# First pass of an eight-core attention block: order of the first loads, values by thirds of their columns, later rotary tables, reserved PSUM banks

### What is the reference?

```python
h = rms_norm(x, g_attn_norm)                       # x: (4, 4096, 2048)
proj = h @ w_in                                    # columns: q_lat 512, kv_lat 256, k_rope 64,
                                                   #          fq 1024, fk 1024, fv 1024, f_logit 8
q = rms_norm(q_lat, g_q_lat) @ w_uq                # MLA heads, rotary part rotated by cos, sin
kv = rms_norm(kv_lat, g_kv_lat) @ w_ukv
o_mla = block_attention(q_mla, k_mla, v_mla, ...)  # chunk mask, 8 heads
c = cumsum(log_sigmoid(f_logit + b_forget))
o_fox = block_attention(q_fox, k_fox, v_fox, ..., c)   # 8 heads
x = x + concat(rms_norm(o_mla), rms_norm(o_fox)) @ w_out
x = x + (silu(h2 @ w_gate) * (h2 @ w_up)) @ w_down     # h2 = rms_norm(x)
return rms_norm(x, g_final_norm)
```

### Which lines change?

The first two tiles of x are loaded whole, into places of their own (some of them in the space of weights that come later), by the same GpSimd queue as the weights, in the order: tile 0, first third of the value weights, tile 1, the other two thirds, the latent weights, the key weights; the query weights follow once their space is free. A value unit now makes one third of the columns of a block of 128 positions with one bank instead of all columns with three. The first two tiles run all values first, then latents and keys of each, then the queries of tile 0. The rotary tables are computed after the second tile has been prepared. In the later tiles too the values come first; the banks of a latent are left out of the round (`held`) until the third key or query unit behind it. The sum of squares is added up to a quarter on VectorE, so that one matmul for each chunk of four slices is left of four; the loads of the next tile are issued one to two steps of the weave ahead of their use.

```diff
-    w_vf = din("w_vf", [128, 16, 1032])
+    w_vf = din("w_vf", [3, 128, 16, 344])
...
-        k_wvf, wvf = A.alloc("wvf", [16, 1032], BF16)
+        k_wvf, wvf = A.alloc("wvf", [3, 16 * 344], BF16)
+        wvf = wvf.rearrange("p a (k c) -> p a k c", k=16)
...
+        def rope_tables():
+            tb0 = off_fq
...
+            for q in range(4):
+                dma("act", pos_i[q * 32:(q + 1) * 32, :], pos_d[q * 1024:(q + 1) * 1024].partition_broadcast(32), [], [(k_pi, q)], "pos")
...
+            act(cosT, t1, AF.Sin, [k_t1, k_hpib], [k_cos], bias=hpib, scale=-1.0)
...
+            act(sinT, t1, AF.Sin, [k_t1, k_hpib], [k_sin], bias=hpib, scale=-1.0)
+            act(kk_, pos_f, AF.Sign, [k_pf], [k_kk])
...
+            for ri, (tl, kt) in enumerate(((cosT, k_cos), (sinT, k_sin), (t1, k_t1))):
+                for q in range(4):
+                    dma("act", ROPE[ri][:, q * 1024:(q + 1) * 1024], tl[q * 32:(q + 1) * 32, :], [kt], [("ROPE", ri, q)], "rope")
...
+        xst = []
+        for c in range(4):
+            xst.append(A.at("xst%d" % c, [4, 512], F32, off_fq + 8192 * c))
+        for c in range(2):
+            xst.append((("xs", c), xs[:, c]))
+        for c in range(2):
+            xst.append(A.at("xst%d" % (4 + c), [4, 512], F32, off_ql + 8192 * c))
+        xst[4] = ((k_xs, 0), xs[:, 0])
+        xst[5] = ((k_xs, 1), xs[:, 1])
+
+        def x0_load(t):
+            for c in range(4):
+                k_, t_ = xst[4 * t + c]
+                dma("pool", t_, xT[t][:, c * 4:(c + 1) * 4], [], [k_], "xst%d" % (4 * t + c))
+
+        x0_load(0)
+        dma("pool", wvf[:, 0], w_vf[0], [], [(k_wvf, 0)], "wvf0")
+        x0_load(1)
+        for j in range(1, 3):
+            dma("pool", wvf[:, j], w_vf[j], [], [(k_wvf, j)], "wvf%d" % j)
         for i in range(4):
             dma("pool", wkl[:, i * 4:(i + 1) * 4], w_kl[:, i * 4:(i + 1) * 4], [], [(k_wkl, i)], "wkl%d" % i)
-        for i in range(4):
-            dma("pool", wvf[:, i * 4:(i + 1) * 4], w_vf[:, i * 4:(i + 1) * 4], [], [(k_wvf, i)], "wvf%d" % i)
         for h in range(8):
             dma("pool", wfk[:, h], w_fk[h], [], [(k_wfk, h)], "wfk%d" % h)
-        dma("pool", wql, w_ql, [], [k_wql], "wql")
-        for h in range(8):
-            dma("pool", wfq[:, h], w_fq[h], [], [(k_wfq, h)], "wfq%d" % h)
 
         bkc_ = [0]
 
+        held = set()
+
         def nbank():
+            while bkc_[0] % 7 in held:
+                bkc_[0] += 1
             b = bkc_[0] % 7
             bkc_[0] += 1
             return b
...
         def slot_of(t):
             return t if t < 2 else (t - 1) % 2
 
+        def xbuf(t, c):
+            if t < 2:
+                return xst[4 * t + c]
+            r = c % 2
+            return (k_xs, r), xs[:, r]
+
         def prep_load(t, c):
-            r = (t * 4 + c) % 2
-            dma("sp", xs[:, r], xT[t][:, c * 4:(c + 1) * 4], [], [(k_xs, r)], "xs%d" % r)
+            k_, t_ = xbuf(t, c)
+            dma("sp", t_, xT[t][:, c * 4:(c + 1) * 4], [], [k_], "xs%d" % (c % 2))
 
         def prep_vec(t, c):
-            r = (t * 4 + c) % 2
+            r = c % 2
             s = slot_of(t)
-            act(sq[:, r].rearrange("p a b -> p (a b)"), xs[:, r].rearrange("p a b -> p (a b)"), AF.Square, [(k_xs, r)], [(k_sq, r)])
+            kx, xv = xbuf(t, c)
             for kk in range(4):
                 k = c * 4 + kk
-                ts("dve", hT[:, s, k], xs[:, r, kk], gat[:, k:k + 1], None, ALU.mult, None, [(k_xs, r), k_gat], [(k_hT, s, k)])
+                ts("dve", hT[:, s, k], xv[:, kk], gat[:, k:k + 1], None, ALU.mult, None, [kx, k_gat], [(k_hT, s, k)])
+            xf = xv.rearrange("p a b -> p (a b)")
+            act(xf, xf, AF.Square, [kx], [kx])
+            x2 = xv.rearrange("p (a b) c -> p a b c", a=2)
+            tt("dve", x2[:, 0], x2[:, 0], x2[:, 1], ALU.add, [kx], [kx])
+            tt("dve", sq[:, r, 0], xv[:, 0], xv[:, 1], ALU.add, [kx], [(k_sq, r)])
 
         def prep_pe(t, c):
-            r = (t * 4 + c) % 2
+            r = c % 2
             s = slot_of(t)
-            for kk in range(4):
-                mm(banks[7][:, 0:512], onesb, sq[:, r, kk], c == 0 and kk == 0, c == 3 and kk == 3, [k_onesb, (k_sq, r)], [BK[7]])
+            mm(banks[7], onesb, sq[:, r, 0], c == 0, c == 3, [k_onesb, (k_sq, r)], [BK[7]])
             if c == 3:
-                act(rbc[:, s], banks[7][:, 0:512], AF.Ln, [BK[7], k_epsb], [(k_rbc, s)], bias=epsb, scale=1.0 / D)
+                act(rbc[:, s], banks[7], AF.Ln, [BK[7], k_epsb], [(k_rbc, s)], bias=epsb, scale=1.0 / D)
...
                 b = nbank()
                 bs.append(b)
+                if ch < nch - (nch % 2):
+                    held.add(b)
                 for k in range(16):
                     mm(banks[b][:, 0:512], w[:, k, ch * 128:(ch + 1) * 128], hT[:, s, k], k == 0, k == 15, [(k_hT, s, k), kws(k)], [BK[b]])
...
-        def u_V(t, blk):
+        def u_V(t, blk, j):
             s = slot_of(t)
             n = t * 4 + blk
-            bs = [nbank(), nbank(), nbank()]
+            b = nbank()
             for k in range(16):
-                for j in range(3):
-                    mm(banks[bs[j]][:, 0:344], hT[:, s, k, blk * 128:(blk + 1) * 128], wvf[:, k, j * 344:(j + 1) * 344], k == 0, k == 15,
-                       [(k_hT, s, k), (k_wvf, k // 4)], [BK[bs[j]]])
-            v = vc_[0] % 2
+                mm(banks[b][:, 0:344], hT[:, s, k, blk * 128:(blk + 1) * 128], wvf[:, j, k], k == 0, k == 15, [(k_hT, s, k), (k_wvf, j)], [BK[b]])
+            v = vc_[0] % 4
             vc_[0] += 1
             rs = rnat[:, s, blk:blk + 1]
-            act(vst[:, v, 0:344], banks[bs[0]][:, 0:344], AF.Identity, [BK[bs[0]], (k_rnat, s)], [(k_vst, v, 0)], scale=rs)
-            ts("dve", vst[:, v, 344:688], banks[bs[1]][:, 0:344], rs, None, ALU.mult, None, [BK[bs[1]], (k_rnat, s)], [(k_vst, v, 1)])
-            act(vst[:, v, 688:1024], banks[bs[2]][:, 0:336], AF.Identity, [BK[bs[2]], (k_rnat, s)], [(k_vst, v, 2)], scale=rs)
-            ts("dve", flog[:, n, :], banks[bs[2]][:, 336:344], rs, None, ALU.mult, None, [BK[bs[2]], (k_rnat, s)], [(k_flog, n)])
-            dma("sp", VF[n * 128:(n + 1) * 128, :], vst[:, v], [(k_vst, v, i) for i in range(3)], [("VF", n)], "vst%d" % v)
+            w = 344 if j < 2 else 336
+            if j == 1:
+                ts("dve", vst[:, v, 0:w], banks[b][:, 0:w], rs, None, ALU.mult, None, [BK[b], (k_rnat, s)], [(k_vst, v)])
+            else:
+                act(vst[:, v, 0:w], banks[b][:, 0:w], AF.Identity, [BK[b], (k_rnat, s)], [(k_vst, v)], scale=rs)
+            if j == 2:
+                ts("dve", flog[:, n, :], banks[b][:, 336:344], rs, None, ALU.mult, None, [BK[b], (k_rnat, s)], [(k_flog, n)])
+            dma("sp", VF[n * 128:(n + 1) * 128, j * 344:j * 344 + w], vst[:, v, 0:w], [(k_vst, v)], [("VF", n, j)], "vst%d" % v)
...
+        def kq_units(t):
+            st = {}
+            u = [lambda: st.__setitem__("kl", u_kl(t)), lambda: u_K(t, 0), lambda: u_kln(t, st["kl"])]
+            u += [lambda: u_K(t, 1), lambda: (u_K(t, 2), held.clear())]
+            u += [lambda h=h: u_K(t, h) for h in range(3, 8)]
+            return u
+
+        def own_units(t):
+            st = {}
+            u = [lambda: st.__setitem__("ql", u_ql(t)), lambda: u_Q(t, 0), lambda: u_qln(t, st["ql"])]
+            u += [lambda: u_Q(t, 1), lambda: (u_Q(t, 2), held.clear())]
+            u += [lambda h=h: u_Q(t, h) for h in range(3, 8)]
+            return u
+
         def tile_units(t):
-            own = t % 2 == 0
-            st = {}
-            u = [lambda: st.__setitem__("kl", u_kl(t)), lambda: u_V(t, 0), lambda: u_kln(t, st["kl"])]
-            u += [lambda b=b: u_V(t, b) for b in range(1, 4)]
-            u += [lambda h=h: u_K(t, h) for h in range(8)]
-            if own:
-                u += [lambda: st.__setitem__("ql", u_ql(t)), lambda: u_Q(t, 0), lambda: u_qln(t, st["ql"])]
-                u += [lambda h=h: u_Q(t, h) for h in range(1, 8)]
-            return u
+            u = [lambda b=b, j=j: u_V(t, b, j) for b in range(4) for j in range(3)]
+            return u + kq_units(t) + (own_units(t) if t % 2 == 0 else [])
 
         def prep_units(t):
-            u = []
-            for c in range(4):
-                u.append([lambda c=c: prep_load(t, c)])
-                u.append([lambda c=c: prep_vec(t, c)])
-                u.append([lambda c=c: prep_pe(t, c)])
-            return [x[0] for x in u] + [lambda: prep_nat(t)]
+            def both(*fs):
+                return lambda: [f(*a) for f, a in fs]
+            return [both((prep_load, (t, 0)), (prep_load, (t, 1))),
+                    both((prep_vec, (t, 0)), (prep_load, (t, 2))),
+                    both((prep_vec, (t, 1)), (prep_load, (t, 3)), (prep_pe, (t, 0))),
+                    both((prep_vec, (t, 2)), (prep_pe, (t, 1))),
+                    both((prep_vec, (t, 3)), (prep_pe, (t, 2))),
+                    both((prep_pe, (t, 3)),),
```

(101 more changed lines are left out.)

### What does the profiler show before the change?

One profiled execution on the slowest core, in us unless ns is written; L12 is line 12 of the kernel. 1 busy time (PEld: TensorE's weight loads), 2 busy tenths in 40 slices (PEclk: granted clock), 3 DMA queues, 4 the chain that ended last, 5 costly groups with the idle time before them and its releaser, 6 DMA issues.

```text
span 4178.6 us, 58928 instructions; the slowest of 8 cores (4153.3 to 4178.6 us)
## 1 busy us (share of the span) xinstructions
PE 3726.1 (89%) x21222; PEld 1838.7 (44%) x21222; DVE 1441.7 (35%) x2413; ACT 988.0 (24%) x1468; POOL 428.7 (10%) x513
## 2 busy tenths in 40 slices
PE   1788989895888888888999999999999999999998
PEld 0444444443555555555444444434444444443443
DVE  2122222222655553433553222333224232233324
ACT  1101111112766666666221000000002000000002
POOL 1000000004101021100000111111110111111110
PEclk8899999997999999999999999999999999999999
DMA  9312222226323248121487977755678956775562
GB/s 203 81 55 68 74 74 68 79 65 160 96 91 107 89 111 165 49 56 57 155 208 196 97 80 79 78 61 66 76 80 215 128 66 76 80 81 62 66 78 89
DMA packets 499354, 403.97 MB, mean 97 GB/s; under 512 B 396144, under 2 KB 448112, under 8 KB 485416
## 3 DMA queue, kind: packets, MB, share of 16 engines
q0 software_dynamic: 405936, 223.97, 39.7%
q1 hardware_dynamic: 91504, 174.10, 12.7%
q10 hardware_dynamic: 1632, 2.13, 0.2%
HBM read 469.83 MB, written 96.67 MB: 136 GB/s over the span
## 4 chain that ended last, share of the span: by engine, by line
PE 75%; DVE 11%; DMA 7%; issue 5%; ACT 2%; DVEq 0%; ACTq 0%; POOL 0%; SPq 0%; POOLq 0%
PE bank L290 74%; DVE arena L314 7%; DMA arena<-xT 2%; ACT arena L303 2%; DVE arena L311 2%; DMA arena<-w_gate 2%; DVE arena L322 1%; DMA s_ktm<-arena 1%; PE bank L293 1%; DMA arena<-pos 1%; DMA arena<-c_ones 1%; DVEq L134 0%; DVE arena L1056 0%; ACTq L287 0%; DMA s_cb<-arena 0%
## 5 line engine op out<-in xcount | busy, mean ns | idle before, releaser
L290 PE MATMUL bank<-arena 128*128 128x512 bf16 (+4 forms) x20708 | 3700.9, 337 | 379.2 <-ACT arena L303 154.5
L290 PEld LDWEIGHTS bank<-arena 128*128 128x128 bf16 (+1 forms) x20708 | 1810.4, 99 | 2254.9 <-issue 693.2
L303 ACT ACTIVATE arena<-bank 128x1024 bf16<-128x1024 f32 (+6 forms) x784 | 515.9, 667 | 2110.2 <-PE bank L290 1991.0
L314 DVE TENSOR_TENSOR arena<-bank,arena 128x512 f32<-128x512 f32 (+3 forms) x828 | 541.8, 660 | 536.7 <-PE bank L290 490.7
L314 DVE TENSOR_TENSOR arena<-arena,bank 128x512 bf16<-128x512 f32 x176 | 121.1, 688 | 1095.8 <-PE bank L290 1088.7
L303 ACT ACTIVATE arena<-bank,arena 128x512 bf16<-128x512 f32 (+3 forms) x456 | 282.1, 665 | 428.6 <-PE bank L290 426.4
L303 ACT ACTIVATE arena<-arena 128x2048 bf16<-128x2048 f32 (+5 forms) x174 | 165.9, 955 | 434.4 <-DMA arena<-xT 232.5
L322 DVE SCALAR_TENSOR_TENSOR arena<-bank,arena 128x512 f32<-128x512 f32 (+1 forms) x224 | 160.0, 732 | 207.2 <-PE bank L290 191.3
L314 DVE TENSOR_TENSOR arena<-arena 128x512 f32<-128x512 f32 (+7 forms) x281 | 175.8, 642 | 43.8 <-ACT arena L303 21.9
L287 POOL DMA_DIRECT2D arena<-w_gate x88 | 101.4, 1152 | 773.2 <-PE bank L290 773.2
L314 DVE TENSOR_TENSOR bank<-bank,arena 128x256 f32<-128x256 f32 x128 | 55.3, 432 | 210.3 <-PE bank L290 210.3
(11 more groups left out here) (40 smaller groups left out, 279.7 us busy)
## 6 DMA issues: line engine op xcount, KB each, us to landing
arena<-w_gate POOLq DMA_DIRECT2D x88, 512.0 KB, 7.0
arena<-w_up POOLq DMA_DIRECT2D x88, 512.0 KB, 8.6
arena<-w_down POOLq DMA_DIRECT2D x88, 512.0 KB, 10.3
arena<-xT SPq DMA_DIRECT2D x32, 1024.0 KB, 6.9
arena<-x_own SPq DMA_DIRECT2D x16, 1024.0 KB, 5.6
s_x<-arena SPq DMA_DIRECT2D x16, 1024.0 KB, 5.4
arena<-s_x SPq DMA_DIRECT2D x16, 1024.0 KB, 19.4
out<-arena SPq DMA_DIRECT2D x16, 1024.0 KB, 3.9
```

The lines of the kernel that those rows point to most:

```text
L290: return P.op("pe", lambda e: e.matmul(out, lhsT=lhsT, rhs=rhs, start=start, stop=stop), reads=reads, writes=writes)
L303: return P.op("act", lambda e: e.activation(out=out, in_=in_, func=func, **kw), reads=reads, writes=writes)
L314: return P.op(eng, lambda e: e.tensor_tensor(out=out, in0=in0, in1=in1, op=op), reads=reads, writes=writes)
```

### How long did it take before?

| | before |
|---|---|
| time, median of 3 runs | 4193.97 us (4193.75 to 4196.92) |
| time of the profiled execution | 4180.14 us |
| span of its slowest core (core 2) | 4178.6 us |
| spans of the 8 cores | 4153.3 to 4178.6 us |
| PE (TensorE matmul) busy | 3726.1 us, 89% of the span |
| DVE (VectorE) busy | 1441.7 us, 35% |
| ACT (ScalarE) busy | 988.0 us, 24% |
| POOL (GpSimd) busy | 428.7 us, 10% |
| chain of work that ended last | PE 75%, DVE 11%, DMA 7%, issue 5%, ACT 2% |

### What was expected?

TensorE was taken to bound the first pass, the only part changed; gains of 95 us (first two tiles), 75 us (tiles 2 to 6) and 10 us (constant) sum to 180 us, giving 4014 us, range 3975 to 4062 us.

### What happened to the run time?

Faster: a run takes 2.3% less time than it did.

The changed kernel takes 4096.47 us against 4193.97 us: ratio 0.9768, 95% interval 0.9746 to 0.979, so 2.3% faster. The forecast was 4014 us with a range of 3975 to 4062 us: the direction was right, the gain about half of what was expected (97 us instead of 180).

A forecast was written before the change was run, and what follows sets the result against it.

The forecast's parts named there:

- a wait on a constant: TensorE's 29.0 us wait for a constant behind the weight queue was to shorten by perhaps 10 us.
- adding up the squares on VectorE: In tiles 2 to 6, one statistics matmul of four is left, so 2589 matmuls lose 60.
- Tiles 2 to 6: 75 us forecast: In the first pass, these tiles were to take 477 us instead of 552.5 us, 75 us less.
- 463 us of matmuls: TensorE's work in tiles 2 to 6: 2529 matmuls at 0.183 us each.
- the 14 us: Time left over in tiles 2 to 6 beside the 463 us of matmuls, making 477 us.
- the waits on the latent's norm: TensorE's 36.3 us of waits on VectorE in tiles 2 to 6 should mostly go, with the clock dips.
- The first two tiles: 95 us forecast: At the start of the first pass, both tiles were to end near 253 us, 95 us earlier.
- a start at 42 us: TensorE could start near 42 us, with x of tile 0 and a third of the value weights loaded first.
- 176 us of matmuls: TensorE's work on the first two tiles: 961 matmuls at full clock, about 176 us.
- the 27 us: First loads, x of tile 0 and a third of the value weights: 5.6 MB at 205 GB/s, 27 us.
- the 35 us: Added in the first two tiles for the slow clock at first and evictions queued behind the rotary tables.
- The way to the other side: Evictions behind rotary tables and in-order preparation stall TensorE 2 us in each of 96 value units, 192 us: 4206 us; slower 0.03.

### Why was the prediction too hopeful by half?

**The main cause.** The change makes the kernel 97 us faster (4096.47 against 4193.97 us) because TensorE gets work sooner and then waits less often: on the core that was slowest before, the first two tiles end 66.5 us earlier (281 instead of 347.5 us) and tiles 2 to 6 take 42 us less (505 instead of 547). The forecast had 95 and 75 us for these, and 10 us for a wait on a constant. What keeps it from more is a part that the prediction booked as a gain: adding up the squares on VectorE. With the squares in a buffer of their own and the sums given back to TensorE as four matmuls a chunk, 96 matmuls more, the first pass ended 37.5 us earlier (879.3 against 916.8 us, mean of the eight cores), the kernel took 4041.21 us (a single time), and TensorE was busy for 628.33 of 628.33 us at the full granted clock; from 170 to 800 us it waited on none of the cores, where the changed kernel waited 35 to 41 us on each from 225 to 800 us.

**Tiles 2 to 6: 75 us forecast, 42 measured.** The forecast was 463 us of matmuls and 14 us for everything else. The matmuls were sized well: the kernel with the sums by matmul takes 479.4 us for these tiles without a wait and at full clock, and 60 matmuls of 0.2176 us of that are those that the change saves, so 466.3 us are left. The failed step is the 14 us that were allowed for all waits and for the lowered clock: 38.7 us were measured (505 less 466.3), 27.2 us of idle time and 11.5 us of lowered clock. The prediction said that the waits on the latent's norm on VectorE should mostly go; 22.0 of 30.5 us stayed. A chunk's preparation had become scaling on VectorE, squares on ScalarE (written over x, so only when the scaling was done), additions on VectorE, so that VectorE stood for 2.11 us in the middle of it, and the norm of the latent, for which two or four banks are kept, came behind: TensorE ran out of banks for up to 6.4 us, and its next matmuls ran at 1.2 GHz (0.45 us each).

**A place in a queue more than a load.** VectorE was busy for 173.2 of those 505 us; it had time for the additions. With all additions kept on VectorE, but issued one step later and the statistics matmul a step behind them, the ratio to the kernel before was 0.9697 (0.9675 to 0.9719) and the first pass ended 27.9 us earlier than in the change as made. So the order accounts for 27.9 of the 37.5 us. Counted with the 21 us of matmuls that VectorE's additions save, 58 us were lost by them (an estimate), of which the new order gives back about half. From 225 to 800 us TensorE still waited for 20.1 us, against 34.6 in the change as made; whether all of the rest is order was not settled, nor were additions on VectorE tried with the squares in a buffer of their own. The Trainium skill says in "TensorE: Matmul & The Clock Gate", section "Architectural detail: the array is 16× 32×32, not 1× 128×128", that the queues of ScalarE and VectorE are strictly first in, first out; the trace agrees, the latent's norm beginning on VectorE at 523.53 us, right where the additions ended.

**The first two tiles: 95 us forecast, 66.5 measured.** The forecast was a start at 42 us, 27 of them for loads, then 176 us of matmuls at full clock and 35 us for a slow clock and for evictions behind the rotary tables. The first value matmul came at 37.5 us, near the forecast, but by luck: the loads did not set it. With the sums by matmul it comes at 28.3 us, as soon as the value weights were there (0.52 us of waiting for them), so the 27 us were right for the loads; in the change as made the preparation of tile 0 set it, 5.8 us for each of four chunks. The failed step is the 35 us, which measured 64: from 35.67 to 281 us TensorE was idle for 47 us, and the lowered clock cost some 17 us (198 us busy, for matmuls that take some 181 us at 0.2176 us for 512 columns and 0.148 us for 344, an estimate). The items that were named would have fitted, 14.0 us behind the tables and the 17 us. Left out were TensorE's waits for the preparation of the next tile, again squares and additions in turn: 22.5 us for tile 1 and 9.6 us for tile 2. The longest of these on core 2, and the one behind the tables (start, duration, what, in brackets the wait ahead of it and what ended it):

```profile
59.90 0.59 PE L290 MATMUL bank<-arena 128*128 128x512 bf16 x1 [10.44 <-DVE arena L314]
65.68 0.58 PE L290 MATMUL bank<-arena 128*128 128x512 bf16 x1 [5.20 <-DVE arena L314]
71.47 0.58 PE L290 MATMUL bank<-arena 128*128 128x512 bf16 x1 [5.20 <-DVE arena L314]
...
109.51 55.35 PE L290 MATMUL bank<-arena 128*128 128x344 bf16 x304 [13.99 <-ACT arena L303]
```

Making the start still earlier no longer helped: with the sums by matmul the first value was stored 10 us sooner, yet the first query at 240.9 instead of 242.0 us. What then stands in the way is that the value stores are now made while the weights are still coming. From the DMA issues of the changed kernel up to 200 us on core 2 (count, size of one, median us from issue to landing), the stores of the first two thirds of a block:

```profile
s_vf<-arena SPq DMA_DIRECT2D x16, 86.0 KB, 14.8
```

And in the kernel before, from 120 to 347 us, when the loads were nearly over, the stores of whole blocks:

```profile
s_vf<-arena SPq DMA_DIRECT2D x8, 256.0 KB, 2.1
```

With four staging buffers, evictions wait for these stores. In the kernel with the sums by matmul, from 84 to 150 us, VectorE and ScalarE waited for this, and TensorE for VectorE's evictions (L318; total, times, longest):

```profile
PE bank L290 <- DVE arena L318: 19.9, 8, 8.4
DVE arena L318 <- DMA s_vf<-arena: 48.9, 8, 14.8
ACT arena L303 <- DMA s_vf<-arena: 61.4, 5, 51.3
```

In the change as made the evictions waited for stores too (27.0 and 35.4 us from 35 to 150 us), but TensorE, at a granted clock of 0.82 from 100 to 145 us, did not stand still for it. The prediction had loads and matmuls in its sum, but not these stores. More staging buffers were not tried. The Trainium skill says in "DMA: Bandwidth & Descriptors", section "Queues, rings and completion order", that each engine goes round between the queues that have work for it; here a store on the SyncE queue landed after 14.8 us beside the GpSimd queue's loads, at a third of the size of those that took 2.1 us. That it had to share agrees with this; in what order an engine took the two queues is shown by no run here.

**What made the start earlier.** No single part. With the rotary tables first again, the first query came 17.5 us later and the pass ended 15.3 us later. With x through two buffers again, these were 18.6 and 14.3 us. With the loads in their old order, but all of x under way at once, 1.6 and 5.7 us: the order of need, on which the prediction built its start, was worth the least of the three. The first query came 49.2 us earlier by the whole change; how these parts add up was not tried, nor was the change without value units by thirds.

**Held banks.** Without banks kept back for the latents, in the kernel with the sums by matmul, four waits of 1.5 to 2.2 us came up and the pass ended 9.4 us later. The waits of 5.5 us, one in every tile of the kernel before, stayed away all the same; that they went because one-bank units follow a latent now is argued, not shown.

**The constant: 10 us forecast, minus 4 measured.** The wait for a constant behind the weight queue was to shorten, as the space for the loads ahead of it comes free earlier, and grew from 29.0 to 32.6 us. The space was free earlier (a weight load that had waited 36.46 us for TensorE in GpSimd's queue now waits 0.32 us), and that step was right; the failed one is that the later latent was to cost less than this brings. The latent of the last tile now comes late, and GpSimd's queue waits for its store before it goes on to the constants (in the changed kernel, core 2; the load of `s_kvn` waits 18.78 us):

```profile
826.42 3.77 POOL L287 DMA_DIRECT2D arena<-s_kvn  x7
848.97 0.54 POOL L287 DMA_DIRECT2D arena<-s_kvn  x1 [18.78 <-DMA s_kvn<-arena]
...
852.12 0.55 POOL L287 DMA_DIRECT2D arena<-c_ones  x1
```

**The way to the other side.** Evictions behind tables and preparation did stall TensorE, but by tens of microseconds in the first two tiles (14.0 and 32.1 us), not by 2 us in each of 96 value units (192 us).

### What carries over to other kernels?

Work taken off the busiest engine isn't free because the engine that gets it has time: count the hand-overs that it adds, and look at what stands behind them in that engine's order. Here 21 us of matmuls (96 of 0.218 us) were saved, and the pass still ended 37.5 us later than with them given back. When work is moved into the time of the first loads, its stores move there too, and take longer to land (14.8 us instead of 2.1): look whether the staging buffers suffice. An undo of one part at a time tells more than the sum of the change: the part with the plainest gain was the one that cost.

### What did the runs show of the hardware that was not expected?

Waits of 6 us cost more than 6 us: behind each of the three of 5.9 to 6.4 us in tiles 2, 4 and 6 of the changed kernel TensorE's next matmuls ran at the lower level, 1.2 GHz (granted clock 0.77 from 335 to 345 us, 0.50 from 528.3 to 531.8, 0.57 from 721.2 to 726), while behind those of 1.5 to 1.7 us the clock stayed at 1.00. This cost 11.5 us beside 27.2 us of idle time. With no wait, the granted clock stayed at 1.00 for 628 us on end on the core that was read, while all eight cores ran the same pass.
